# Mixture-of-experts layer: the last expert pair peeled from the loop, its output product done half by half, and the last sum's squares moved to ScalarE

### What does this kernel compute?

```python
def clamped_swiglu(h):
    glu, lin = jnp.split(h, 2, axis=-1)
    glu = jnp.minimum(glu, SWIGLU_LIMIT)
    lin = jnp.clip(lin, -SWIGLU_LIMIT, SWIGLU_LIMIT)
    return glu * jax.nn.sigmoid(SWIGLU_ALPHA * glu) * (lin + 1.0)
...
    def step(acc, blk):
        e, tok, g = blk
        h = x_pad[tok] @ w1[e] + b1[e]
        y = clamped_swiglu(h) @ w2[e] + b2[e]
        return acc.at[tok].add(y * g[:, None].astype(y.dtype)), None
...
        x = x + moe_ffn(xn, router_w[l], router_b[l], moe_w1[l], moe_b1[l], moe_w2[l], moe_b2[l])
    return rmsnorm(x, final_norm_scale)
```

### Which lines change?

The loops run over 15 pairs on ScalarE and VectorE, and over 14 on TensorE, where two pairs are written out behind the loop. The last pair has no gather, no biases and no selection for a next one; a further round loads and prepares its own. In the w2 product the two halves of the columns are now the outer loop and the two row blocks the inner one. The squares of the last sum are done by ScalarE, with its accumulator, and VectorE does the additions alone. VectorE and ScalarE read the number of rounds into a register at the start of the first round. The diff, cut to its core:

```diff
@@
-G0_ROUND, G1_ROUND = 1 + EP * G0_PAIR + 2, 1 + EP * G1_PAIR + 2
+G0_ROUND, G1_ROUND = EP * G0_PAIR + 2, EP * G1_PAIR + 2
@@
+        def count_of_rounds(eng):
 
             eng.wait_ge(rounds_ready, 1)
-            n = eng.value_load(rounds_i[0:1, 0:1], min_val=1, max_val=MAX_ROUNDS)
+            return eng.value_load(rounds_i[0:1, 0:1], min_val=1, max_val=MAX_ROUNDS)
+
+        def further_rounds(eng, body, n=None):
+
+            if n is None:
+                n = count_of_rounds(eng)
             with eng.If(n > 1):
@@ SyncE
-            def load_rest(r, ii, odd, next_i=None):
+            def load_rest(r, ii, odd, last=False):
 
                 g, i = pair_number(r, ii, odd)
-                sp_.wait_ge(bias_ready, g + 1)
-                load_biases(sp_, bass.ds(i * 2 + 2, 2) if next_i is None else slice(0, 2))
+                if not last:
+                    sp_.wait_ge(bias_ready, g + 1)
+                    load_biases(sp_, bass.ds(i * 2 + 2, 2))
@@ TensorE
-                    gather(r * (EP + 1) + (i + 2))
+                    if last_pair:
+                        a0, a1 = a0 - 1, a1 - 1
+                    else:
+                        gather(g + 2)
...
-                        for kk in range(2):
-                            k = 2 * m + kk
-                            for half in range(2):
+                        for half in range(2):
+                            for kk in range(2):
+                                k = 2 * m + kk
...
-                        if m == 0:
+                        if m == 0 and not last_pair:
                             pe.wait_ge(glu_ready, g * 2 + 3)
                             pe.wait_ge(bias_ready, g + 2)
                             first_biases((0, 1))
-                        if m == 1:
+                        if m == 1 and not last_pair:
                             pe.wait_ge(lin_ready, g * 2 + 3)
                             first_biases((2, 3))
 
-                with pe.Fori(0, EP // 2) as ii:
+                with pe.Fori(0, EP // 2 - 1) as ii:
                     for odd in range(2):
                         pair(pe.snap(ii * 2 + odd), odd)
+                pair(EP - 2, 0)
+                pair(EP - 1, 1, last_pair=True)
@@ ScalarE
+                n = count_of_rounds(act) if isinstance(r, int) else None
...
+                with act.Fori(0, EP - 1) as i:
+                    pair(i)
+                pair(EP - 1, last_pair=True)
+
+                e0, e1 = u0 + EP * G0_PAIR, u1 + EP * G1_PAIR
+                for t in range(TT):
+                    for half in range(2):
+                        act.wait_ge(g_free[half], (e1 if half else e0) + (t + 1))
+                        fn(by_token(row(4))[:, t, half * NB:(half + 1) * NB], xs[:, t, half * NB:(half + 1) * NB],
+                           ACT.Square, accum_out=sumsq[:, t, half:half + 1]).then_inc(squares_summed, 1)
+                return n
@@ VectorE
                 if isinstance(r, int):
                     gates_and_rounds()
+                    n = count_of_rounds(dve)
...
-                        if last:
-                            dve.wait_ge(g_free[half], uses[half] + (t + 1))
-                            square_sum(t, half, by_token(row(4))).then_inc(squares_summed, 1)
                     if last:
                         dve.wait_ge(squares_summed, r * 4 + 4)
...
-                    dve.wait_ge(b2_used, g + 1)
-                    split_biases(g + 2)
+                    if not last_pair:
+                        dve.wait_ge(b2_used, g + 1)
+                        split_biases(g + 2)
```

More of the change, by code:

```diff
@@ L331, in split_low @@
                   .then_inc(done, 1)
-        def further_rounds(eng, body):
+        def count_of_rounds(eng):
             eng.wait_ge(rounds_ready, 1)
-            n = eng.value_load(rounds_i[0:1, 0:1], min_val=1, max_val=MAX_ROUNDS)
+            return eng.value_load(rounds_i[0:1, 0:1], min_val=1, max_val=MAX_ROUNDS)
+        def further_rounds(eng, body, n=None):
+            if n is None:
+                n = count_of_rounds(eng)
             with eng.If(n > 1):
@@ L463, in load_round @@
                     wait_used(r * EP - 1, PAIR_CHUNKS - 1)
+                    sp_.wait_ge(bias_ready, r * EP)
+                    load_biases(sp_, slice(0, 2))
                     for j in range(SLOTS):
@@ L472, in load_round @@
                 load_first(r, EP // 2 - 1, 0)
-                load_rest(r, EP // 2 - 1, 1, next_i=0)
+                load_rest(r, EP // 2 - 1, 1, last=True)
             load_round(0)
@@ L837, in expert_round, with pair @@
                     pe.wait_ge(g_free[1], u1)
-                if isinstance(r, int):
+                    pe.wait_ge(bias_ready, r * EP + 1)
+                    first_biases((0, 1, 2, 3))
+                else:
                     first_biases((2,))
-                gather(r * (EP + 1) + 1)
+                gather(r * EP + 1)
                 if isinstance(r, int):
                     first_biases((3,))
-                def pair(i, odd):
-                    g = pe.snap(i + r * EP)
+                def pair(i, odd, last_pair=False):
+                    g = i + r * EP
+                    g = g if isinstance(g, int) else pe.snap(g)
                     a0 = u0 + 1 + i * G0_PAIR
@@ L912, in pair @@
                             first_biases((0, 1))
-                        if m == 1:
+                        if m == 1 and not last_pair:
                             pe.wait_ge(lin_ready, g * 2 + 3)
                             first_biases((2, 3))
-                with pe.Fori(0, EP // 2) as ii:
+                with pe.Fori(0, EP // 2 - 1) as ii:
                     for odd in range(2):
                         pair(pe.snap(ii * 2 + odd), odd)
+                pair(EP - 2, 0)
+                pair(EP - 1, 1, last_pair=True)
                 done = (r + 1) * EP
                 for t in range(TT):
-                    scatter(t, (u0 + 1 + EP * G0_PAIR, u1 + 1 + EP * G1_PAIR), done * 2 + 2, last=True)
+                    scatter(t, (u0 + EP * G0_PAIR, u1 + EP * G1_PAIR), done * 2 + 2, last=True)
             def slot_fill(g, odd, j):
@@ L1152, in expert_round, with pair @@
                 gather_out((u0, u1))
-                with act.Fori(0, EP) as i:
-                    g = act.snap(i + r * EP)
+                n = count_of_rounds(act) if isinstance(r, int) else None
+                def pair(i, last_pair=False):
+                    g = i + r * EP
+                    g = g if isinstance(g, int) else act.snap(g)
                     a0 = u0 + 1 + i * G0_PAIR
@@ L1163, in expert_round @@
                     act.wait_ge(hidden_full, g * 4 + 4)
-                    gather_out((a0 + 3, a1 + 2))
+                    if last_pair:
+                        a0, a1 = a0 - 1, a1 - 1
+                    else:
+                        gather_out((a0 + 3, a1 + 2))
                     for j in range(2):
@@ L1173, in expert_round @@
                            scale=slot_gate[:, 0:1]).then_inc(yH_out, 1)
-            expert_round(0)
-            further_rounds(act, expert_round)
+                with act.Fori(0, EP - 1) as i:
[8 more added lines that the diff above has]
+                return n
+            further_rounds(act, expert_round, expert_round(0))
             for t in range(TT):
@@ L1488, in expert_round @@
                     v.tensor_scalar(posm, posm, -float(CAP), None, ALU.add).then_inc(posm_ready, 1)
+                    dve.wait_ge(b2_used, r * EP)
+                    split_biases(r * EP + 1)
                 dve.wait_ge(posm_ready, r + 1)
@@ L1493, in expert_round @@
                 v.memset(selT[:].bitcast(fp32), 0.0).then_inc(scatter_empty, 1)
+                n = None
                 if isinstance(r, int):
                     gates_and_rounds()
+                    n = count_of_rounds(dve)
                 def add_back(uses, last=False):
-                    for n in range(4):
-                        t, half = n // 2, n % 2
+                    for q in range(4):
+                        t, half = q // 2, q % 2
                         cols = slice(half * NB, (half + 1) * NB)
@@ L1504, in add_back, with pair @@
                                         ALU.add).then_inc(g_free[half], 1)
-                        if last:
-                            dve.wait_ge(g_free[half], uses[half] + (t + 1))
-                            square_sum(t, half, by_token(row(4))).then_inc(squares_summed, 1)
                     if last:
                         dve.wait_ge(squares_summed, r * 4 + 4)
-                with dve.Fori(0, EP) as i:
-                    g = dve.snap(i + r * EP)
+                def pair(i, last_pair=False):
+                    g = i + r * EP
+                    g = g if isinstance(g, int) else dve.snap(g)
                     a0 = u0 + 1 + i * G0_PAIR
@@ L1521, in expert_round @@
                     v.tensor_tensor(selG4, selG4, of_pair(gateE, i2), ALU.mult).then_inc(selG_ready, 1)
```

(12 more changed lines are left out.)

### What did one profiled run look like?

The page is one execution under the profiler, slowest core; times in us unless marked ns, Lnnn a source line. Parts: engine busy times, 40 slices in busy tenths (PEclk is TensorE's granted clock), DMA queues, the critical chain, the costliest instruction groups (busy, mean ns, idle before and its releaser), DMA issues.

```text
span 1268.1 us, 15350 instructions
## 1 busy us (share of the span) xinstructions
PE 1133.1 (89%) x6050; PEld 588.8 (46%) x6050; DVE 419.1 (33%) x680; ACT 266.9 (21%) x445; POOL 166.8 (13%) x89
## 2 busy tenths in 40 slices
PE   6899899989999999989898989898888988898985
PEld 6898788987444343323333333333232323232332
DVE  6998674265222111211212121211111212122223
ACT  6366475431021010201011010101010102020101
POOL 5333435350000000000000000000000000000000
PEclk9899899998999999999999999999999999999998
DMA  8444232497899999999999999999999999999993
GB/s 259 153 173 162 104 134 100 168 346 315 329 420 421 422 421 421 422 421 422 421 422 420 422 421 422 420 422 421 422 421 422 422 421 422 420 422 421 422 420 135
DMA packets 80185, 449.41 MB, mean 354 GB/s; under 512 B 8180, under 2 KB 10316, under 8 KB 31000
## 3 DMA queue, kind: packets, MB, share of 16 engines
q1 hardware_dynamic: 78680, 447.76, 86.7%
q10 hardware_dynamic: 1472, 1.20, 0.3%
HBM read 447.89 MB, written 1.05 MB: 354 GB/s over the span
## 4 chain that ended last, share of the span: by engine, by line
PE 47%; DMA 35%; SPq 9%; DVE 4%; ACT 3%; issue 2%; POOL 0%; DVEq 0%; ACTq 0%
DMA arena<-in_moe_w 19%; DMA ring<-in_moe_w 16%; PE bank L902 11%; PE bank L856 10%; SPq L398 9%; PE bank L815 5%; PE bank L590 5%; PE bank L592 5%; PE bank L591 5%; PE bank L784 1%; ACT high_w L974 1%; PE bank L886 1%; ACT arena L1147 1%; DVE arena L1316 1%; PE bank L657 1%
## 5 line engine op out<-in xcount | busy, mean ns | idle before, releaser
L856 PE MATMUL bank<-ring,arena 128*64 128x512 f32 x1536 | 348.8, 598 | 58.2 <-DMA ring<-in_moe_w 58.2
L856 PEld LDWEIGHTS bank<-ring,arena 128*64 128x64 f32 x1536 | 102.8, 136 | 284.5 <-issue 175.2
L902 PE MATMUL bank<-ring,arena 128*64 128x512 f32 x768 | 173.6, 597 | 0.0
L568 POOL TENSOR_TENSOR arena<-arena 128x512 f32<-128x512 f32 x32 | 42.1, 1317 | 904.4 <-ACT arena L1162 904.4
L856 PE MATMUL bank<-arena 128*64 128x512 f32 x512 | 116.7, 598 | 28.9 <-DMA arena<-in_moe_w 28.9
L1162 ACT ACTIVATE arena<-arena 128x512 f32<-128x512 f32 x32 | 20.2, 630 | 552.8 <-DVE arena L1537 552.8
L590 PE MATMUL bank<-xnH,high_w 128*128 128x256 f32 x384 | 112.8, 294 | 4.9 <-issue 4.4
L330 POOL TENSOR_TENSOR low_w<-ring,high_w 128x2048 fp32r<-128x2048 f32 x20 | 96.1, 4803 | 147.0 <-ACT high_w L974 147.0
L1559 DVE SCALAR_TENSOR_TENSOR yL<-bank,slot_gate,yH 128x512 fp32r<-128x512 f32 x32 | 24.0, 751 | 274.9 <-ACT yH L1172 274.1
L592 PE MATMUL bank<-xnH,low_w 128*128 128x256 f32 x384 | 109.7, 286 | 0.0
L591 PE MATMUL bank<-xnL,high_w 128*128 128x256 f32 x384 | 109.7, 286 | 0.0
(11 more groups left out here) (217 smaller groups left out, 1197.2 us busy)
## 6 DMA issues: line engine op xcount, KB each, us to landing
ring<-in_moe_w SPq DMA_DIRECT2D x144, 2048.0 KB, 32.3
arena<-in_moe_w SPq DMA_DIRECT2D x48, 2048.0 KB, 32.6
ring<-in_w_in SPq DMA_DIRECT2D x13, 2048.0 KB, 8.1
ring<-in_w_attn_proj SPq DMA_DIRECT2D x2, 2048.0 KB, 7.6
ring<-in_w_rec_proj SPq DMA_DIRECT2D x2, 2048.0 KB, 7.8
ring<-in_w_out SPq DMA_DIRECT2D x2, 2048.0 KB, 8.7
ring<-in_w_in SPq DMA_DIRECT2D x2, 1024.0 KB, 6.7
arena<-in_x SPq DMA_DIRECT2D x2, 512.0 KB, 3.7
```

What stands on the lines that cost most here:

```text
L568: pl.tensor_tensor(sig[:, c], glu[:, c], sig[:, c], ALU.mult) \
L856: last = mm(H[b][s, :], xgT[:, k, s], w[:, e, b * NB:(b + 1) * NB], start=False, stop=(k == W1_CHUNKS - 1))
L902: last = mm(Y[half][s, :], actT[:, k, s], w[:, e, kk, half * NB:(half + 1) * NB], start=False, stop=(k == DC - 1))
```

### What were the times without the change?

| | value |
|---|---|
| median of three runs | 1269.09 us (1268.94 to 1269.58) |
| profiled execution: time, span | 1269.87 us, 1268.1 us |
| PE busy | 1133.1 us, 89% |
| VectorE (DVE) busy | 419.1 us, 33% |
| ScalarE (ACT) busy | 266.9 us, 21% |
| GpSimd (POOL) busy | 166.8 us, 13% |
| moved by DMA | 449.41 MB, mean 354 GB/s |
| mean granted TensorE clock | 0.984 |

### What did the forecast say?

The weight stream was taken to bound nearly all of the expert stage; 1.35 us from the last pair plus 1.5 from the tail made about 2.9, called 3.0 with the bias load: 1266.1 us, range 1264.0 to 1268.6.

### What happened to the run time?

Run time stayed within half a per cent, down by 0.34%.

The changed kernel took 1264.91 us in the median of 8 runs (1262.10 to 1265.46), the kernel before 1269.11 us in as many (1267.80 to 1269.58). The ratio is 0.9966, with a 95% interval of 0.9957 to 0.9975: 4.2 us, a third of a per cent, and clear of the noise. The profiled executions have spans of 1261.5 and 1268.1 us, which is 6.6 us. So 2.4 us of that come from somewhere else, and the comparison has to be made stage by stage.

What follows compares the result with a forecast made beforehand.

Steps and rivals of the forecast that it cites:

- faster by over 0.2%: Whole kernel: the change makes it faster by over 0.2%, chance 0.58, against 0.36 within 0.2% and 0.06 slower.
- The weight stream sets the time through the expert stage: Nearly all of the expert stage: the unchanged 403 MB of weights set the time; only work behind the last chunks moves.
- Peeling the last pair would give 1.35 us: Last pair on TensorE: without gather and bias fills it gains 1.35 of 1.8 us, as w2's last bytes land late.
- The bias load that no longer stands in the stream: Weight stream: losing a small bias load lifts the forecast gain from about 2.9 to 3.0 us.
- the time of the landing: End of the weight stream: the last bytes of w2 land only at about 1247.75 us.
- The sub-step that w2 would start 0.5 us sooner: Last pair: transposes need activated rows, finished by VectorE at 1236.0, so w2 starts perhaps 0.5 us sooner despite the dropped gather.
- The forecast's way to a slower kernel: Last pair: instruction fetches or a second table load stall TensorE or ScalarE some 6 us, giving 1272 us; slower, chance 0.06.
- Doing w2 by halves would give nothing: Last w2 product: first half's output starts early, but the second half's chain still follows the last matmul; no gain.
- The tail would give 1.5 us: Behind the last matmul: squares beside the additions save time, the table load cancels the early read's gain; 1.5 us in all.
- The last square: Behind the last matmul: with squares on ScalarE beside the additions, it comes after 5.5 us instead of 7.0.
- The table load for the root: ScalarE, behind the squares: this 1.28 us load, hidden before, takes back the gain from shrinking 1.56 us to some 0.6.

### Why was the prediction right, and which term was too small?

The forecast was 1266.1 us with a range of 1264.0 to 1268.6, and faster by over 0.2% as the likeliest case. Measured were 1264.91 us against 1269.11, a ratio of 0.9966 (0.9957 to 0.9975). The direction and the places were right; the gain was 4.2 us where 3.0 were forecast, and one term carries the difference.

**The main cause is the work behind the last matmul.** From the end of the last matmul to the end of the span it took 15.23 us before and 12.30 us after, 2.93 us of the 4.2. The kernel before with only the squares moved to ScalarE took 1266.16 us against 1267.98 on the same chip (ratio 0.9986, 0.9976 to 0.9995), with a tail of 13.26 us; with the early read of the rounds as well, and no other part of the change, the tail was 12.35 us. Taking the squares back to VectorE in the changed kernel made the tail 14.32 us, 2.02 us more, though some 0.4 us of that is a later landing of the stores, which took 2.9 us instead of 2.5. Before, VectorE took turns, an addition of 0.69 us and a square of 0.69 us, four times over; afterwards two engines share that.

**The weight stream sets the time through the expert stage, and only what stands behind its last chunks can move.** Right but for the small bias load within the stream. From 500 to 1100 us both kernels move 421 GB/s with the DMA engines full.

**Peeling the last pair would give 1.35 us, of which TensorE alone could give 1.8, as the last w2 chunk lands late.** It measured 0.93 us, from the first matmul with the last w1 chunk to the last matmul. The bias load that no longer stands in the stream, for which the forecast added 0.1 us, gave 0.30 more: the step between the last two w1 chunks is 5.28 us before and 4.98 after, 5.19 to 5.33 in the four kernels with that load and 4.96 to 4.98 in the four without. That is 1.23 us together where the forecast had 1.45. The reason given was right, but the time of the landing was read too early, at 1247.75 us, off the DMA rate: the trace records the last landing at 1248.36 us, where TensorE needed the chunk at about 1249.3, so some 1.0 us was to be had. The sub-step that w2 would start 0.5 us sooner was wrong too, though the landing hides it: counted from the last w1 chunk's first matmul it started after 7.29 us instead of 8.78. VectorE no longer splits the next pair's biases in front of the clamps, and began these 1.12 us after that mark and not 1.50; and its first product with the gated rows took 0.69 us where before it took 1.77 beside a GpSimd product. TensorE gave back what it won beyond the landing. With the peeled pair alone it waited 0.67 and 1.25 us for the last two w2 chunks and reached the last matmul after 23.45 us; in the changed kernel its granted clock fell to half for some 3 us, it waited 0.50 us, and reached it after 23.43. In all four kernels with the peeled pair this stretch took 23.40 to 23.45 us. The landing of the last chunk sets that end. The forecast's way to a slower kernel, written-out pairs that stall on instruction fetches, isn't seen there: TensorE waits for VectorE's rows and for weights alone.

**Doing w2 by halves would give nothing, because the second half's chain follows the last matmul either way.** Right: with the old order put back the tail was 12.30 us again, and the time 1264.11 us, a ratio of 0.9970 to the kernel before.

**The tail would give 1.5 us: this is the term that was mis-sized; it measured 2.93.** The difference has three pieces.
- The last square was put at 5.5 us behind the last matmul instead of 7.0. It ended at 5.03: each reading of the accumulator overlaps the next square, so that the last ones follow each other every 0.62 us.
- The table load for the root was expected to take back what the early read of the rounds gives, so the root was in effect put some 7.3 us behind the last matmul. It came at 6.34 us where it had been at 8.79. From 5.5 to 7.3 us there is room for the load and some 0.5 us of branch in front of it, and ScalarE has no branch there that shows: the load starts 0.01 us after the last accumulator read. VectorE has its 0.6 us, but beside the load. The early read alone shortened the tail by 0.87 us, and together with the squares the two gave 2.88, so it wasn't taken back.
- Nothing was forecast for the final norm, and it gave 0.5 us. The mean squares now come 0.71 us ahead of the root, where it was 0.25, so GpSimd's product of 1.26 us starts sooner against VectorE's first one, which took 0.75 us instead of 1.21; the three products took 2.08 us instead of 2.54.

On the table load, the Trainium skill (ScalarE: Activation LUTs, What ACT_TABLE_LOAD costs) gives about 1283 ns for the load and about 1380 ns of drain, 2.66 us for each switch. The load agrees, 1.28 us in every trace here. The drain isn't seen: the load began 0.01 us after the last square's accumulator read, and the root 0.02 us after the load. By the Trainium skill's sum, as an estimate, the root would have come 1.4 us later; the measurement decides. On the final products, the Trainium skill says (SBUF — State Buffer, Who interferes with whom) that a VectorE instruction with two inputs in SBUF contends with a GpSimd instruction that reads SBUF, and the one that comes later waits. The trace agrees: the two engines' products overlap by 0.66 us before and 0.20 after, 0.46 less, and VectorE's products are 0.46 us shorter. No run here took GpSimd's product away, so it is argued from overlap and not shown.

**What stays open.** The traces give 0.87 us for the early read alone, 1.2 for the peeled pair alone and 2.1 for the two together, but the medians gave none, none and 1.45. Single runs of one kernel spread over 3 to 7 us; in the eight profiles the second router product already starts between 307.5 and 311.8 us, ahead of all that the change acts on. The intervals of some 1.2 us either way hold both readings. Whether a part of these small gains is lost ahead of the last pair isn't settled. In the kernel with the two together 0.4 us of the missing 0.65 lies outside the span of the instructions: time less span was 2.1 to 2.2 us in its runs and 1.7 to 1.9 in those of all others. Why its stores, and those of the peeled pair alone, take 2.9 us to land instead of 2.4 or 2.5, and why the wait behind the last square is 0.4 us shorter in these two, stays open as well. For the whole change the sum of the stretches, 4.16 us, and the medians, 4.2 us, agree.

### What carries over to other kernels?

When a stream of weights sets the time, look for the gain behind its last transfer, and there look first for one engine that does two jobs in turn while another is idle. Before a wait in the tail is priced, list for each engine what its sequencer has to do there, as their cost differs by engine: here a register read with its branch cost VectorE 1.2 to 1.6 us and ScalarE 0.2 to 0.4, the branch alone cost VectorE 0.26 to 0.65 us and ScalarE 0.02 or less. Compare two traces of a streaming kernel by stretches between marks of the last stage, as the absolute times carry the luck of everything ahead: 2.4 of the 6.6 us between these two profiles did not come from the stretches that the change acts on.

### What did the runs show of the hardware that was not expected?

Taking work away from TensorE came with a lower clock. Windows of the changed kernel in the last pair, TensorE alone:

```profile
1226.00:1229.00 3.00, 3.00 (x16) 1.00 1.02 423
1229.00:1232.00 3.00, 1.14 (x6) 1.00 0.98 410
1232.00:1234.00 2.00, 1.77 (x8) 0.66 1.05 438
1234.00:1236.00 2.00, 2.00 (x8) 0.50 0.98 410
1236.00:1238.00 2.00, 2.00 (x10) 0.98 1.05 426
```

And of the kernel before:

```profile
1229.00:1232.00 3.00, 3.00 (x16) 1.00 1.00 415
1232.00:1234.00 2.00, 2.00 (x19) 1.00 1.05 438
1234.00:1236.00 2.00, 2.00 (x21) 1.00 0.98 410
```

The gather had kept TensorE busy while VectorE worked out the activation. Without it TensorE was busy for 1.14 of 3 us, and then its granted clock fell to 0.50, the 1.2 GHz level, until about 1236 us. The first 48 matmuls of w2 took 11.99 us, where 32 and 16 of them at the full clock took 7.09 and 3.65 us in the kernel with the peeled pair alone. That kernel had as long a gap, 0.96 of 3 us busy, and kept 1.00, so the drop doesn't come every time: it stands in three of the four kernels without the gather, and in none of the four with it, whose granted clock is 1.00 there. It cost nothing here, as the last w2 chunk landed later than TensorE needed it in both.

The same low level stands in the profiles of all eight kernels at the routing, about 308 to 318 us in the changed kernel and the one before, and there it isn't free: the weight stream waits for the first slot behind a gather that took 5.26 or 6.29 us, by how soon the clock came back.
